# The gate products of an mLSTM stage: from four column strips of TensorE to one accumulation in one strip

**Trace summary.** The page is one execution under the profiler, slowest core; times in us unless marked ns, Lnnn a source line. Parts: engine busy times, 40 slices in busy tenths (PEclk is TensorE's granted clock), DMA queues, the critical chain, the costliest instruction groups (busy, mean ns, idle before and its releaser), DMA issues. The chain is left out here.

```text
span 3800.8 us, 43148 instructions
## 1 busy us (share of the span) xinstructions
PE 3590.5 (94%) x17211; PEld 2855.6 (75%) x17211; DVE 2200.5 (58%) x2988; ACT 977.3 (26%) x1986; POOL 381.8 (10%) x174
## 2 busy tenths in 40 slices
PE   7997899999999989986899999999999999989989
PEld 6664677888888768866678888887777777767687
DVE  6667477555557574999574444447433334346493
ACT  1566130000003251133250000003112223332462
POOL 0114023232221001313000000000000000000000
PEclk9998899999999999999899999999999999989999
DMA  4100222322223121110111111112112212142222
GB/s 165 34 23 23 78 78 72 113 81 81 81 81 109 56 92 45 45 56 23 39 67 67 44 44 44 44 60 107 68 45 87 81 59 78 62 174 84 83 67 78
DMA packets 137409, 267.66 MB, mean 70 GB/s; under 512 B 11696, under 2 KB 42532, under 8 KB 137252
## 3 DMA queue, kind: packets, MB, share of 16 engines
q1 hardware_dynamic: 137252, 265.50, 19.6%
HBM read 220.39 MB, written 45.09 MB: 70 GB/s over the span
## 5 line engine op out<-in xcount | busy, mean ns | idle before, releaser
L130 PE MATMUL banks<-region_parts 128*128 128x512 f32 x2650 | 1063.2, 401 | 31.8 <-DVE constants L477 8.6
L132 PE MATMUL banks<-region_parts,weight_chunks_parts 128*128 128x512 f32 x2112 | 824.6, 390 | 0.0
L131 PE MATMUL banks<-weight_chunks_parts,region_parts 128*128 128x512 f32 x1984 | 778.8, 393 | 0.0
L132 PE MATMUL banks<-region_parts 128*128 128x512 f32 x1632 | 641.4, 393 | 0.0
L130 PEld LDWEIGHTS banks<-region_parts 128*128 128x128 f32 x2650 | 502.8, 190 | 144.5 <-DVE region_parts L124 13.6
L132 PEld LDWEIGHTS banks<-region_parts,weight_chunks_parts 128*128 128x128 f32 x2112 | 397.0, 188 | 84.4
L131 PEld LDWEIGHTS banks<-weight_chunks_parts,region_parts 128*128 128x128 f32 x1984 | 377.3, 190 | 80.4 <-issue 4.1
L131 PE MATMUL banks<-region_parts 128*128 128x512 f32 x1018 | 397.6, 391 | 0.0
L482 ACT ACTIVATE region<-constants 128x512 f32<-128x512 f32 x128 | 81.2, 634 | 1219.8 <-DVE constants L477 1219.8
L130 PE MATMUL banks<-region_parts,extra_parts 128*128 128x512 f32 x992 | 392.2, 395 | 0.9 <-PEq L1733 0.5
L131 PE MATMUL banks<-region_parts,extra_parts 128*128 128x512 f32 x992 | 386.2, 389 | 0.0
(11 more groups left out here) (388 smaller groups left out, 4734.4 us busy)
## 6 DMA issues: line engine op xcount, KB each, us to landing
weight_chunks<-in_w_in SPq DMA_DIRECT2D x19, 2048.0 KB, 8.3
weight_chunks<-in_w_up SPq DMA_DIRECT2D x16, 2048.0 KB, 8.2
weight_chunks<-in_w_down SPq DMA_DIRECT2D x16, 2048.0 KB, 7.8
extra<-in_w_ada SPq DMA_DIRECT2D x16, 1536.0 KB, 10.7
x_spill<-region SPq DMA_DIRECT2D x32, 512.0 KB, 2.6
weight_chunks<-in_w_out SPq DMA_DIRECT2D x8, 2048.0 KB, 7.9
region<-x_spill SPq DMA_DIRECT2D x32, 512.0 KB, 6.4
f_spill<-region SPq DMA_DIRECT2D x64, 256.0 KB, 2.0
```

The source lines that it names most:

```text
L130: pe.matmul(out, m.parts(lhs[0]), m.parts(rhs[0]), start=first, stop=False)
L131: pe.matmul(out, m.parts(lhs[0]), m.parts(rhs[1]), start=False, stop=False)
L132: return pe.matmul(out, m.parts(lhs[1]), m.parts(rhs[0]), start=False, stop=last)
```

**Starting point.**

| | before |
|---|---|
| median of 3 runs | 3804.76 us |
| profiled execution, its own time | 3802.54 us |
| span of the profile | 3800.8 us |
| mean granted TensorE clock | 0.974 |
| TensorE matmuls busy (PE) | 3590.5 us, 94% |
| TensorE weight loads busy (PEld) | 2855.6 us, 75% |
| VectorE busy (DVE) | 2200.5 us, 58% |
| ScalarE busy (ACT) | 977.3 us, 26% |
| GpSimd busy (POOL) | 381.8 us, 10% |

**Computes.**

```python
xc = jax.nn.silu(causal_depthwise_conv(xm, conv_w, conv_b))
q_m = block_diag_proj(xc, w_q_blk)
k_m = block_diag_proj(xc, w_k_blk)
v_m = block_diag_proj(xm, w_v_blk)
gates = jnp.concatenate([q_m, k_m, v_m], axis=-1) @ w_gate.astype(q_m.dtype) + \
    b_gate.astype(q_m.dtype)
i_pre, f_pre = gates[..., :MLSTM_HEADS], gates[..., MLSTM_HEADS:]
```

**Change tried.** The two sources accumulate into the same 8 partitions, in one group of sixteen products for each half, and both halves use partitions 0 to 7, in two banks. The bias is loaded once instead of twice. VectorE makes one operation for each half (add the bias) instead of two, and waits for each half by itself: the last two increments of `gates_done` release one half each.

```diff
--- before.py
+++ after.py
@@ -2393,13 +2393,6 @@
     def half_of(t, half):
         return t[:, half * HALF:(half + 1) * HALF]
 
-    def lanes(t, half):
-        at = 32 * (2 * half + t - 1)
-        return slice(at, at + 8)
-
-    def gate_part(t, half):
-        return m.bank[lanes(t, half), half, :]
-
     with nc.Block() as block:
         @block.sync
         def _(sp):
@@ -2408,8 +2401,7 @@
             for n, w in enumerate((a.w_q_blk_3, a.w_k_blk_3, a.w_v_blk_3)):
                 sp.dma_start(m.blk[:, n], w.rearrange("(k b) c d -> (b c) k d", k=NK)).then_inc(s.small_in, 16)
             sp.dma_start(m.wgate, a.w_gate_3.rearrange("(k p) g -> p k g", p=P)).then_inc(s.small_in, 16)
-            for half in range(2):
-                sp.dma_start(m.bgate[lanes(1, half), :], a.b_gate_3.rearrange("(g o) -> g o", o=1)).then_inc(s.small_in, 16)
+            sp.dma_start(m.bgate[0:8, :], a.b_gate_3.rearrange("(g o) -> g o", o=1)).then_inc(s.small_in, 16)
             for k in range(NK):
                 sp.wait_ge(s.sx_ready, k + 1)
                 sp.dma_start(a.sx_spill[k], m.gb[:, k % 2, :]).then_inc(s.spilled[k % 2], 16)
@@ -2425,7 +2417,7 @@
 
                 if g == 2:
                     pe.wait_ge(s.spread_in, 16)
-                    pe.wait_ge(s.small_in, 112)
+                    pe.wait_ge(s.small_in, 96)
                     for d in range(4):
                         mm = pe.matmul(m.bank[:, 4 + d, 0:192], spread[:, d * P:(d + 1) * P],
                                        m.wgate.rearrange("p k g -> p (k g)"), start=True, stop=True)
@@ -2439,8 +2431,9 @@
                 pe.wait_ge(s.xc_ready, k + 1)
                 for half in range(2):
                     for t, src in ((1, xc[k]), (2, xm[:, k, :])):
-                        pe.matmul(gate_part(t, half), mixed[:, t, k, :], src[:, half * HALF:(half + 1) * HALF],
-                                  start=(k == 0), stop=(k == NK - 1), skip_group_check=True).then_inc(s.gates_done, 1)
+                        mm = pe.matmul(m.bank[0:8, half, :], mixed[:, t, k, :], src[:, half * HALF:(half + 1) * HALF],
+                                       start=(k == 0 and t == 1), stop=(k == NK - 1 and t == 2), skip_group_check=True)
+                    mm.then_inc(s.gates_done, 1)
             for k in range(NK):
                 gates(k)
 
@@ -2558,7 +2551,7 @@
 
         @block.gpsimd
         def _(pool):
-            pool.wait_ge(s.small_in, 112)
+            pool.wait_ge(s.small_in, 96)
             for n, k in enumerate(order):
                 if n:
                     pool.wait_ge(s.v_done, 2 * n)
@@ -2616,11 +2609,10 @@
                 dve.tensor_tensor(rows[0:4, :], rows[0:4, :], rows2[0:4, :], ALU.add).then_inc(s.m_ready, 1)
             for b in range(2):
                 dve.wait_ge(s.spilled[b], 16 * NK // 2)
-            dve.wait_ge(s.gates_done, 4 * NK)
             for half in range(2):
-                p, row = lanes(1, half), half_of(rows[0:8], half)
-                m.dve_link(dve, dve.tensor_scalar(row, gate_part(1, half), m.bgate[p, :], None, ALU.add))
-                dve.tensor_tensor(row, row, gate_part(2, half), ALU.add).then_inc(s.gates, 1)
+                dve.wait_ge(s.gates_done, 2 * NK - 1 + half)
+                dve.tensor_scalar(half_of(rows[0:8], half), m.bank[0:8, half, :], m.bgate[0:8, :], None,
+                                  ALU.add).then_inc(s.gates, 1)
             for n in range(NK):
                 if n == 2:
                     forget_rows()
```

**Predicted.** TensorE's program order was taken as the limit: gates +47 us (serialization +20.6 us and a halved clock), about 2 us lost behind, 1 to 2 us back, sum +47 us, 3852 us. Predicted 3850 us, range 3820 to 3860 us.

**Effect.** New time over old: 1.0055, so slower.

The changed kernel takes 3826.2 us (median of 5, 3825.56 to 3828.56) against 3804.76 us (median of 5, 3802.54 to 3808.71): slower, ratio 1.0055 with a 95% interval of 1.0044 to 1.0066, or +21.4 us (17 to 25 us). The profiled execution took 3827.57 us, its span is 3825.8 us.

A forecast was written before the change was run, and what follows sets the result against it.

The forecast's parts named there:

- serialization on the path: Gate matmuls on TensorE: 64 records one behind the other at 0.43 us, 27.5 us instead of 6.9 us, +20.6 us.
- the clock: TensorE during the gates: likeliest falls to 1.2 GHz and stays, gates about 54 us, +47 us with serialization included.
- 2 us more behind them: Dense projections behind the gates: lose about 2 us more before the clock is back.
- about 3824 us, held out at 3 in 10: Whole kernel if the clock stays full during the serial gates: +19.5 us, 3824 us; chance 3 in 10.
- what lies behind the gates: VectorE and TensorE after the gate products: dropped additions and a vanished wait give back 1 to 2 us.
- VectorE's two additions: VectorE's work on the gate rows: two additions dropped, part of the 1 to 2 us expected back.
- the 0.67 us for which TensorE waited for VectorE: TensorE's wait for its rows: expected to go, the spill being long done; part of the 1 to 2 us back.

**Why the direction was right and the size was wrong.**

**Main cause.** The change puts all gate products into one column strip, partitions 0 to 7 of the output, where they had been in four. A column strip is the part of the array that serves one of the output places 0, 32, 64 and 96. Products in four strips ran side by side; in one strip they run one behind the other. The 64 gate records went from 16 steps to 64 steps of 0.429 us, and TensorE, which the block projections behind them wait for in program order, was held for 29.21 us instead of 6.99 us. With the two halves in two strips the kernel took 3812.95 us against 3806.29 us for the kernel before measured beside it (+6.7 us) and the gates 15.48 us; with everything in one strip but four separate accumulations in four banks it took 3827.04 us and the gates 29.13 us. So it is the strip, not the shared accumulation. The Trainium skill's "TensorE: Matmul & The Clock Gate", in "Why this matters for your kernels", says the same: small-M outputs should start at partitions 32j so that each lands in its own column group, with 2.38x for three of them; by the traces here it is 29.21 / 6.99 = 4.2x for four, the short clock dip included.

**Right: serialization on the path, +20.6 us.** The prediction took 0.43 us a record from the bunches of the kernel before and added 48 of them. The step measured 0.429 us, and 48 x 0.429 = 20.6 us. It reached the end: with the dip of the clock and what came back behind the gates the stage grew by 21.3 us, and the medians by 21.4 us.

**Wrong: the clock.** The failed step was that products of 8 columns for tens of microseconds would pull TensorE to 1.2 GHz and keep it there, which made a term of about 26 us in the gates, with 2 us more behind them, and moved the sum from about 3824 us, held out at 3 in 10, to 3852 us, given as 3850 us. The granted clock was 1.00 from 3512 to 3532 us, inside the gates, and the only loss was a dip at their start worth 1.7 us. The reading error was to take the low clock seen at two other groups of thin products over to the gates because these are 8 columns wide. Those groups (split_rows, and the ones that spread one row of 4 over 128 partitions) contracted over 8 and 4 rows of the array, and the second is 128 columns wide; the gates contract over 128 rows. The prediction named the 4 rows and made nothing of them. With the gates cut to 8 rows (120 of each 128 features left out), and nothing else changed, the clock was 0.50 from 3512 to 3564 us, the gates took 53.41 us and the kernel 3853.33 us: close to the 54 us and 3852 us that the prediction had drawn, but brought about by the row count and not by the width. With split_rows, 4 columns wide, stretched to 128 rows, the dip behind it was absent (1.00 instead of 0.55 from 3544 to 3548 us). That is one trace, and behind other products of 4 rows the dip was missing once without any such change, so the second test supports the first and would not carry it alone. The same page of the Trainium skill, "What's actually happening", says that the clock follows how busy TensorE has recently been. In the 8-row run TensorE was busy for 48.00 of 48.00 us at 0.50, so here busy time in the profile did not decide it; the measurement stands.

**Partly right: what lies behind the gates.** Forecast were 1 to 2 us back (VectorE's two additions, and the 0.67 us for which TensorE waited for VectorE) and 2 us lost in the block projections until the clock recovered. The loss did not come, since the clock was already full: the first block group took 3.80 us, against 3.87 us before. (With the gates cut to 8 rows it took 6.64 us.) Back came 0.95 us: from the first block group to the eighth 60.40 us instead of 61.35 us. The additions have no part in that in the changed kernel: with them put back, together with separate banks, the same stretch took 60.39 us, as VectorE works on the gate rows while TensorE makes block projections. The wait went because nothing held VectorE any longer: the last of the spills (copies of the scaled convolution output to memory) that had held it until 3515.55 us was issued at 3513.8 us here and landed within 5.7 us, at least 15 us before the gates were ready for VectorE at 3534.59 us.

**Still open.** The dip at the start of the gates, at 0.72 from 3508 to 3512 us after a pause of 2.85 us, is in all four traces in which 128-row gates ran in one strip or two, and absent in the one trace of before, whose pause was as long (2.87 us) but whose products ran four abreast. Whether that is the reason or chance was not tested; it is 1.7 of the 22.2 us. Why few rows go with a low clock is open too: the runs show that they do, with 8 rows and 8 columns, and no row count between 8 and 128 was tried.

**What to carry to other kernels.**

Before merging small-output products into one accumulation, look at whether their records start in bunches: bunches of n mean that the products can take up to n times as long when they share a strip (here 29.21 us instead of 6.99 us with bunches of four), while the VectorE additions that the merge saves may be hidden anyway. Multiply the step between the bunches, not the duration of a record (0.59 us here, against a step of 0.43 us). And when a low clock at another product is the evidence, compare the rows and the columns of both products before carrying it over: here 128 rows by 8 columns ran at 1.00 and 8 rows by 8 columns at 0.50.

**What the runs showed of the hardware that I had not expected.**

Serial 128x8 products of 512 columns ran at a granted clock of 1.00, while 8x8 products of the same length and count ran at 0.50, with TensorE busy throughout in both. And in the one trace taken of it, a tiny operation with the work behind it was shorter when it was given more rows, with weights of zero: eight 8x4 records plus the eight block records behind them spanned 10.57 us (3541.61 to 3552.18), the same with 128x4 records 7.32 us (3542.12 to 3549.44).
